# Wide dilated groups computed from stored tokens: key weights turned onto the queries, value weights applied last

### Which function is being tuned?

```python
DIL_GROUPS = ((128, 1), (512, 4), (2048, 16))      # (window, dilation), 4 heads of 128 each
h = rmsnorm(x, mix_norm_g[l])
proj = h @ w_in[l]                                 # sq, sk, sv: queries, keys, values of 12 heads
# group (window, dil): query t attends t, t-dil, ..., t-window
s = einsum('bnqrhe,bnkrhe->bnrhqk', qb, kk) * scale - slope/dil * (dil * step)    # masked outside the window
m = max(s); p = exp(s - m); den = sum(p)
o = einsum('bnrhqk,bnkrhe->bnqrhe', p / den, vv)
lse = m + log(den)
# the three groups of one head slot are mixed by their denominators
alpha = softmax(stack(lses), axis=0)
o_dil = sum(alpha[..., None] * stack(outs))
```

### Which lines change?

Group 0 (window 128) keeps its projections (now 258 tokens, `nk` and `nv`), with scores in one plain fp32 pass. For groups 1 and 2 no keys or values are projected. Their key weight tiles are transposed on PE (`kt`) and multiply the queries (`absorb`, "qp"); the result, 128 rows of x channels for each of 8 blocks, multiplies the raw x rows, only those tokens that a query's class (token number modulo 4 or 16) can attend. 1/rms of each token multiplies the scores, and again the probabilities. The x rows are turned so that tokens are on partitions, weighed by the probabilities, and the value weights (`wv`) multiply the 130 results. The three groups have separate softmaxes and are mixed by rows of maxima and denominators at the start of the differential heads. The splitting of x into h_hi and h_lo comes after the wide groups; own tokens get a load and a norm of their own at the start; memory projections, wide queries, turned keys and the weighing of them are interleaved; two of the four pairs of memory value tiles are put under the softmax of the wide groups. The rings hold 7 and 16 weight tiles (5 and 14 before). All low parts of weights are now made on POOL. The differential heads, gates and tail are otherwise as before.

```diff
+STEP_N, STEP_MID = GROUPS[2][1], GROUPS[1][1]
+SLOTS = S // STEP_N
+FAR_KEYS = 4 * SLOTS
...
+NEAR = DIL_N[0]
+NEAR_FIRST = DIL_FIRST[0]
...
+MID = (S - (POS_OWN - GROUPS[1][0])) // STEP_MID
+MID_FIRST = S // STEP_MID - MID
+MID_HALO = MID + 1
+WIDE_KEYS = STEP_MID * MID
+MID_COLS = OWN + 2 * DIL_H
...
+EARLY = ([("mk", n) for n in range(4)]
+         + [("q", 2, 0), ("q", 2, 1), ("mk", 4), ("q", 2, 2), ("q", 2, 3), ("mk", 5), ("kt", 2, 0), ("qp", 2, 0), ("mk", 6),
+            ("kt", 2, 1), ("qp", 2, 1), ("mk", 7), ("q", 1, 0), ("q", 1, 1), ("x_sums",), ("mv", 0), ("q", 1, 2), ("q", 1, 3),
+            ("kt", 1, 0), ("qp", 1, 0), ("mv", 1), ("kt", 1, 1), ("qp", 1, 1)])
+LATE_VALUES = [("mv", 2), ("mv", 3)]
...
+X_UNDER = {("q", 2, 0): 0, ("q", 2, 1): 1, ("mk", 4): 2, ("q", 2, 2): 3, ("mk", 5): 4, ("qp", 2, 0): 5, ("mk", 6): 6, ("qp", 2, 1): 7}
+X_SPREAD = ("mv", 0)
...
+            def turn_keys(g, pair):
+                for key in kt_keys(g, pair):
+                    tile, half = raw_tile(TILE["kt", g, key[2]]), key[3]
+                    pe.wait_ge(*loaded(TILE["kt", g, key[2]]))
+                    wait_bank(key)
+                    for i in range(4):
+                        last = pe.transpose(ps[:, FILL[key] % 2, i * P:(i + 1) * P], tile[:, 4 * half + i, :], idn[:, :])
+                    last.then_inc(pj_ready, 1)
+            def absorb(g, pair):
+                pe.wait_ge(pj_free, FILL["kt", g, 2 * pair + 1, 1] + 1)
+                for k in range(NK):
+                    no = qp_no(g, pair, k)
+                    if no >= 4:
+                        pe.wait_ge(*((qp_free_act, (no - 4) // 2 + 1) if no % 2 else (qp_free_dve, (no - 4) // 2 + 1)))
+                    for j in range(2):
+                        last = pe.matmul(ps[:, qp_bank(g, pair, k), j * Q:(j + 1) * Q], raw_tile(TILE["kt", g, 2 * pair + j])[:, k, :],
+                                         q_wide[:, g - 1, 2 * pair + j, :], start=True, stop=True)
+                    last.then_inc(qp_full, 1)
...
+            for item in EARLY:
+                if item[0] == "mk":
+                    if item[1] == 0:
+                        pe.wait_ge(mem_lo, NK)
+                    project(item, item, MEM, lambda k: mn_hi[:, k, :], lambda k: mn_lo[:, k, :])
+                elif item[0] == "q":
+                    pe.wait_ge(own_normed, 1)
+                    project_own(item, TILE[item])
+                elif item[0] == "kt":
+                    turn_keys(*item[1:])
+                elif item[0] == "qp":
+                    absorb(*item[1:])
...
+            pe.wait_ge(qp_free_dve, 2 * NK)
+            pe.wait_ge(qp_free_act, 2 * NK)
+            for k in range(NK):
+                pe.wait_ge(x_in[k], 16)
+            for a in range(4):
+                for k in range(NK):
+                    for r in range(4):
+                        c = 4 * a + r
+                        last = pe.matmul(ps[32 * r:32 * r + 32, SC, a * SLOTS:(a + 1) * SLOTS], qp_far[:, k, 32 * c:32 * c + 32],
+                                         far_tokens(x_raw[:, k, :], c), start=(k == 0), stop=(k == NK - 1),
+                                         tile_position=(0, 32 * r))
+            last.then_inc(wide_s, 1)
+            for k in range(NK):
+                for j in range(4):
+                    row = x_raw[:, k, :]
+                    tokens = mid_tokens(row, 2 + j, MID_FIRST - 1) if j < 2 else far_tokens(row, 12 + j)
+                    last = pe.matmul(ps[32 * j:32 * j + 32, SC + 1, 0:MID_HALO if j < 2 else SLOTS], q_edge[:, k, 32 * j:32 * j + 32],
+                                     tokens, start=(k == 0), stop=(k == NK - 1), tile_position=(0, 32 * j))
+            last.then_inc(wide_s, 1)
+            for r in range(4):
+                for k in range(NK):
+                    last = pe.matmul(ps[:, SC + 2 + r // 2, (r % 2) * MID:(r % 2 + 1) * MID], qp_mid[:, k, r * P:(r + 1) * P],
+                                     mid_tokens(x_raw[:, k, :], r), start=(k == 0), stop=(k == NK - 1))
+            last.then_inc(wide_s, 1)
+            def token_turn(i):
+                c, half = divmod(i, 2)
+                turn(token_key(i), [x_raw[:, 4 * half + k, c::NB] for k in range(4)])
+            token_turns = [lambda i=i: token_turn(i) for i in range(2 * NB)]
+            for item in LATE_VALUES:
+                mem_values(item[1], token_turns)
+            assert not token_turns
+            pe.wait_ge(wide_p, 4)
+            turn(("wide", 0), [pf2[:, b * 2 * P + A * P:b * 2 * P + (A + 1) * P] for b in range(2) for A in range(2)])
+            pe.wait_ge(wide_p, 8)
+            turn(("wide", 1), [pe2[:, s::2] for s in range(2)])
+            pe.wait_ge(wide_p, 9)
+            for i in range(2):
+                turn(("wide", 2 + i), [pm[:, r, s::2] for r in (2 * i, 2 * i + 1) for s in range(2)])
+            for k in range(NK):
+                cols, key = slice(k * P, (k + 1) * P), ("far", k)
+                if k == 0:
+                    pe.wait_ge(tb_free, TURN["wide", 0] + 1)
                 wait_bank(key)
-                values_by_token(pj(key, 2 * P), mn_hi, mn_lo, slice(j * P, (j + 1) * P), W_MEM + NK + 2 * v).then_inc(pj_ready, 1)
-
-            under = {1: mem_sums, 2: mem_rows_spread, X_SUMS: x_sums}
-            for n in range(2 * NK):
-                if n == 0:
-                    pe.wait_ge(mem_lo, NK)
-                if n < NK:
-                    project(("mk", n), W_MEM + n, mn_hi, mn_lo, everything)
+                out_ap = pj(key, HALF).rearrange("p (b c q) -> p b c q", b=2, c=NB)
+                for c in range(NB):
+                    last = pe.matmul(out_ap[:, :, c, :], by_token[:, c, cols], pT_far[:, c, :, :], start=True, stop=True)
+                last.then_inc(pj_ready, 1)
+                if k == 0:
+                    pe.wait_ge(tb_free, TURN["wide", 3] + 1)
+                for i in range(2):
+                    if k >= 2:
...
+                    pe.wait_ge(pj_free, FILL["far", NK - 1] + 1)
+                pe.wait_ge(mid_free, 2 * NK)
+                for h in range(DIL_H):
+                    key = ("wv", g, h)
+                    pe.wait_ge(*loaded(TILE[key]))
+                    wait_bank(key)
+                    for k in range(NK):
+                        last = pe.matmul(pj(key, Q), raw_tile(TILE[key])[:, k, :], (u_far if g == 2 else u_mid)[:, k, h, :],
+                                         start=(k == 0), stop=(k == NK - 1))
+                    last.then_inc(pj_ready, 1)
+            def stats_turn(name, g):
...
+                out_ap = bank(tb(key), Q)
+                for b in range(2):
+                    pe.matmul(out_ap, v_near[:, s, b, :], pT_near[:, s, b, :], start=(b == 0), stop=False, skip_group_check=True)
+                pe.matmul(out_ap[:, 0:HALO], v_near[0:2, s, 2, :], pT_odd[0:2, 32 * s:32 * s + HALO], start=False, stop=True,
+                          skip_group_check=True).then_inc(tb_full, 1)
+            for h in range(DIL_H):
+                project_own(("q", 0, h), TILE["q", 0, h])
+            pe.wait_ge(x_lo, NK)
+            stats = [lambda g=g, name=name: stats_turn(name, g) for g in (1, 2) for name in ("max", "den")]
+            for h in range(DIL_H):
+                project(("nk", h), ("nk", h), NEAR, lambda k: h_hi[:, k, NEAR_FIRST:], lambda k: h_lo[:, k, NEAR_FIRST:], [stats.pop(0)])
+            for h in range(DIL_H):
+                pe.wait_ge(pj_free, FILL["nk", h] + 1)
+                keys = k_near[:, h, HALO:]
+                last = pe.matmul(ps[:, SC + h // 2, (h % 2) * NEAR_OWN:(h % 2 + 1) * NEAR_OWN], q_near[:, h, HALO:Q], keys,
+                                 start=True, stop=True)
+            last.then_inc(near_s, 1)
...
-            for s in range(DIL_H):
-                n0 = W_DIL + 9 * s
-
-                pe.wait_ge(x_lo, NK)
-                steps = dil_steps(s - 1) if s else []
-                for key in dil_keys(s, 0, 2):
-                    project(key, n0 + key[2], h_hi, h_lo, dil_part(key)[1], steps)
-                    if key == ("dk", 0, 0, 0):
-                        x_rows_spread()
+            def tokens_of(h, first):
+                return lambda k: h[:, k, first:first + HALF]
+            for h in range(DIFF_H):
+                steps = diff_steps(h - 1) if h else [lambda: near_values(3)] + [lambda s=s: near_out(s) for s in range(1, DIL_H)]
+                project(("k", h, 0), ("k", h), HALF, tokens_of(h_hi, 0), tokens_of(h_lo, 0), steps)
+                project_own(("q", h), TILE["q", h])
+                project(("k", h, 1), ("k", h), HALF, tokens_of(h_hi, HALF), tokens_of(h_lo, HALF), steps)
...
+            dve.wait_ge(wide_s, 1)
+            for r in range(4):
+                rows = slice(32 * r, 32 * r + 32)
+                dve.tensor_tensor(by_turn(p_far[rows, :]), by_turn(ps[rows, SC, 0:FAR_KEYS]), far_rstd(rows, r),
+                                  ALU.mult).then_inc(wide_scaled, 1)
```

(110 more changed lines are left out.)

1064 lines of the change are left out of this document (670 added, 394 removed).

### What did one profiled run look like?

How to read it: one execution, slowest core, us unless ns; L and a number is a source line. 1 busy time by engine, 2 the same in 40 slices (tenths; PEclk the granted TensorE clock), 3 DMA queues, 4 the chain that set the end, 5 groups by cost and what they waited for, 6 DMA issues and landing times.

```text
span 869.2 us, 12820 instructions; the slowest of 8 cores (821.3 to 869.2 us)
## 1 busy us (share of the span) xinstructions
PE 823.3 (95%) x5424; PEld 754.1 (87%) x5424; DVE 415.2 (48%) x695; ACT 214.1 (25%) x409; POOL 239.5 (28%) x127
## 2 busy tenths in 40 slices
PE   3878889999999999999999999999998999999997
PEld 3878878989998988888898798888997979999996
DVE  3875542343453453554654654644221232455566
ACT  4741110311311311322122121222100112323333
POOL 4924532333333333300600600400100000534343
PEclk9987878888899999999999999999998888888889
DMA  8943831141042051301301301200699965777780
GB/s 268 302 126 119 284 98 49 30 141 49 1 149 69 6 164 49 98 2 49 97 1 49 98 1 49 97 26 20 199 303 331 321 231 178 234 253 262 284 264 28
DMA packets 33257, 116.92 MB, mean 135 GB/s; under 512 B 3504, under 2 KB 5936, under 8 KB 32688
## 3 DMA queue, kind: packets, MB, share of 16 engines
q1 hardware_dynamic: 32336, 110.98, 39.4%
q10 hardware_dynamic: 864, 5.12, 1.6%
HBM read 113.46 MB, written 2.62 MB: 134 GB/s over the span
## 4 chain that ended last, share of the span: by engine, by line
PE 81%; DVE 8%; issue 3%; DMA 3%; SPq 2%; ACT 2%; POOL 1%; DVEq 0%; POOLq 0%; ACTq 0%
PE ps L907 16%; PE ps L609 10%; PE ps L611 10%; PE ps L610 10%; PE ps L627 7%; PE ps L686 5%; PE ps L688 4%; PE ps L687 4%; PE ps L641 3%; PE ps L737 2%; DMA tail_raw<-w_stream 1%; DVE k_lo L1030 1%; PE ps L758 1%; DVE attn L1056 1%; PE ps L837 1%
## 5 line engine op out<-in xcount | busy, mean ns | idle before, releaser
L609 PE MATMUL ps<-h_hi,w_hi 128*128 128x512 f32 (+3 forms) x448 | 171.7, 383 | 3.7 <-DVE k_rows L1020 2.9
L611 PE MATMUL ps<-h_hi,w_lo 128*128 128x512 f32 (+3 forms) x448 | 164.1, 366 | 0.0
L610 PE MATMUL ps<-h_lo,w_hi 128*128 128x512 f32 (+3 forms) x448 | 164.0, 366 | 0.0
L558 POOL TENSOR_TENSOR w_lo<-raw,w_hi 128x1024 fp32r<-128x1024 f32 x51 | 134.5, 2641 | 24.5 <-ACT w_hi L1427 21.3
L556 POOL TENSOR_SCALAR w_hi<-raw 128x1024 fp32r<-128x1024 f32 x39 | 44.0, 1129 | 337.0 <-PE ps L611 147.7
L907 PEld LDWEIGHTS ps<-xg,tail_raw 128*128 128x128 f32 x832 | 112.4, 217 | 1.5
L907 PE MATMUL ps<-xg,tail_raw 128*128 128x130 f32 x832 | 113.1, 303 | 0.0
L609 PEld LDWEIGHTS ps<-h_hi,w_hi 128*128 128x128 f32 x448 | 90.5, 202 | 16.3 <-DVE k_rows L1020 4.1
L611 PEld LDWEIGHTS ps<-h_hi,w_lo 128*128 128x128 f32 x448 | 90.5, 202 | 10.8
L610 PEld LDWEIGHTS ps<-h_lo,w_hi 128*128 128x128 f32 x448 | 90.7, 203 | 8.7
L686 PE MATMUL ps<-w_hi,h_hi 128*128 128x256 f32 x256 | 74.0, 289 | 0.7
(11 more groups left out here) (209 smaller groups left out, 1311.9 us busy)
## 6 DMA issues: line engine op xcount, KB each, us to landing
tail_raw<-w_stream SPq DMA_DIRECT2D x102, 512.0 KB, 6.4
raw<-w_stream SPq DMA_DIRECT2D x92, 512.0 KB, 5.4
x_rows<-x SPq DMA_DIRECT2D x8, 512.0 KB, 12.0
attn<-mem SPq DMA_DIRECT2D x2, 512.0 KB, 7.4
mem_keys<-attn ACTq DMA_DIRECT2D x1, 1024.0 KB, 10.1
mem_values<-attn ACTq DMA_DIRECT2D x1, 1024.0 KB, 12.2
mk<-mem_keys SPq DMA_DIRECT2D x1, 1024.0 KB, 21.6
mv<-mem_values SPq DMA_DIRECT2D x1, 1024.0 KB, 20.3
```

The costliest lines, as they stand in the source:

```text
L558: pool.tensor_tensor(lo, raw_tile(n), hi.bitcast(F32), ALU.subtract).then_inc(w_ready, 1)
L609: pe.matmul(out_ap, w_hi[:, place, k, :], hi[:, k, cols], start=(k == 0), stop=False)
L610: pe.matmul(out_ap, w_hi[:, place, k, :], lo[:, k, cols], start=False, stop=False)
L611: last = pe.matmul(out_ap, w_lo[:, place, k, :], hi[:, k, cols], start=False, stop=(k == NK - 1))
```

### How long did it take before?

| what | value |
|---|---|
| time, two runs | 868.97 and 875.23 us (median 872.1) |
| the profiled execution | 871.01 us, its slowest core (core 2) spans 869.2 us |
| PE busy | 823.3 us, 95% of the span |
| DVE, ACT, POOL busy | 415.2, 214.1, 239.5 us |
| 0 to 80 us: PE busy, clock | 55.63 us; 1.00 to 40 us, then 0.83 and 0.82 |
| 120 to 200 us: PE busy, clock | 78.72 us, 0.80 |
| 200 to 280 us: PE busy, clock | 79.78 us, 0.90 |
| 280 to 480 us: PE busy, clock | 197.91 us, 1.00 |
| 600 to 700 us: PE busy, clock | 95.52 us, 0.93 |
| 700 to 870 us: PE busy, clock | 161.99 us, 0.83 |
| DMA | 116.92 MB; 262 and 330 GB/s in the first two 20 us, 66 GB/s from 120 to 360 us |

### What was expected?

PE was taken to bound the kernel where the change acts (busy 95% of the span). From 872 us, 88 us less PE work and 30 us of new waits gave 814 us; predicted 815 us, range 780 to 855.

### Did it help?

The kernel now needs 6.4% less time.

The changed kernel takes 809.1 us (median of 11 runs) against 872.0 us for the kernel before (10 runs). The ratio is 0.936, 95% interval 0.927 to 0.946, but this set by itself leaves the verdict open (unclear). A later set of runs settles it: 812.2 us against 866.3 us, ratio 0.940 (0.935 to 0.945), faster. The ratios leave out runs in which some cores ran at a lower granted clock than the others, and the profiled run of the kernel before is such a run (median clock 0.931 on cores 0 to 3, 0.965 on cores 4 to 7). By the ratios the fall is 6.0 to 6.4%, some 53 to 55 us, and not the 62.9 us between the two medians.

What follows compares the result with a forecast made beforehand.

Steps and rivals of the forecast that it cites:

- PE work falls by 88 us: Dilated stage on PE: 206 us of work removed (51.5 us per slot), 118 us added, so 88 us less.
- 384 plain fp32 passes of 130 columns, 48 us: Added PE work: absorbing the queries, mid weighing and late value weights, at 0.124 us a pass, 48 us.
- the removed sum: PE work taken out: wide key and value projections, scores, output product and transposes, 51.5 us per slot, 206 us in all.
- 512 narrower passes, between half and all of that price, 45 us: Added PE work: scores on stored tokens and far weighing, at half to all of a 130-column pass's price, 45 us.
- the other side: Slower outcome: strided narrow passes at 0.25 us or more (65 us more), PE idle another 30 us, near 909 us; chance 0.04.
- 180 transposes, 20 us: Added PE work: about 180 transposes, costing 20 us.
- New waits, 30 us: PE waits given back by the new order at wide softmax, split of x and first stage: estimated 30 us.
- Three places: Where new PE waits were expected: wide softmax, late split of x, first stage's loads; 30 us together.
- the wide softmax: Now stands before its weighing with only two value pairs and the token turns under it; part of 30 us of waits.
- the late split of x: Split of x comes late with 16 us of value weights over it; part of 30 us of waits.
- asks more of the loads: First stage demands more of the loads, making PE wait; part of 30 us of new waits.

### Why the prediction held, and where its terms were off

It gave 815 us (780 to 855), 57 us less than 872, and the time is 809.1 us; by the ratio of the two kernels, 0.936, the fall is some 55 us. The main cause of the result is the one it named: PE work bound the kernel, and the keys and values of the two wide groups, projected for 642 and 1,024 tokens in four head slots, were the largest part of the dilated stage. This was shown by leaving out seven of eight channel blocks of those projections in the kernel before, and nothing else: at the same granted clock (0.90 and 0.91) the first differential scores start 110 us earlier, where the matmuls were priced at 132 us, and 23 us of new waits, most of them on DVE, make up the difference. That kernel took 762.0 us in its one run, against a median of 873.2 and a fastest run of 838.0 for the kernel before. The changed kernel replaces the projections by short products with the 130 own queries and the stored tokens, and reaches the first differential scores 56.0 us earlier.

- "PE work falls by 88 us": 206 us of projections, scores, transposes and output products out, 118 us of new work in. Measured up to the first differential scores: 78.5 us less PE busy, at a clock of 0.85 where the kernel before had 0.90. In a later run of the changed kernel, at 0.91, it was 89.7 us less; between two cores at 0.96 and 0.95 (the kernel before, and the changed kernel with its tail ring cut back to 14 tiles) it was 82.7 us less. So at least half of the missing 10 us goes with the clock, and at equal clock the sum was right within 6 us, though its parts were not.
- "384 plain fp32 passes of 130 columns, 48 us" at 0.124 us each. They took 61.7 us (21.1 for weighing the turned keys, 20.7 for the mid weighing, 19.9 for the value weights), 0.161 each. The price had been read where the granted clock was 0.87; they ran between 66 and 257 us, where it was 0.67 to 0.84. This is the largest mis-sized term. The clock is not all of it: on a core with 0.96 from 80 us on, with the tail ring cut back to 14 tiles, they still took 53.5 us, and the mid weighing 0.138 us a pass at 1.00, where a pass of the query projections took 0.109. The removed matmuls of 512 columns were priced at a clock of 1.00 and ran partly at 0.80, so the removed sum was too small as well; that this hid most of the error is inferred from the sum and was not measured by parts.
- "512 narrower passes, between half and all of that price, 45 us": 49.6 us (mid scores 18.5, far weighing 17.9, far scores 8.3, halo scores 4.9). The sum was close and the parts were not: a mid pass of 160 columns cost 0.289 us, because its moving operand steps over three of four numbers (contiguous, 10.8 us in place of 18.5 for all of them), and a far pass only 0.032 us, as it loads 32 columns of weights and not 128 and goes to one of four groups of 32 columns of the array in turn (how much either gives was not separated). The price of 0.25 us for a strided pass, with which the other side was argued, was exceeded by the mid passes, but they are 64 of 512 and not all. That argument also had a slip: 512 passes at 0.25 us are 128 us, which is 83 us more than the 45 taken and not 65, so it would have ended near 927 us and not 909.
- "180 transposes, 20 us": the 128 of them that turn key tiles and x rows alone show 23.2 us busy, part of which overlaps the matmuls around them. Mis-sized, by an estimated 5 to 10 us if the other 52 cost what the prediction took for each (0.11 us).
- "New waits, 30 us": 22.5 us more PE idle up to the first differential scores. Three places were named. Under the wide softmax PE hardly waits at all (0.3 us): two pairs of value tiles and 64 token transposes cover it. Behind the late split of x it waits 6.5 us. The first stage is where the rest lies, 27.3 us of waits (8.9 us of waits of the old first stage, on low parts of weights and on the sums over x, are gone), and not because it "asks more of the loads" in the sense of bandwidth. ACT rounds a weight tile that has not landed before it squares the next x row; with the squares moved ahead of the rounding, and nothing else, the last gate pass came 19.7 us earlier on the slowest core (14 to 21 us over six cores). Moving 25 small table transfers out of the way of the weight tiles, without that, changed nothing (811.7 against 812.2 us). So the mechanism of this step was named too vaguely to find the fault.
- Not in the prediction at all: the tail. It took 10.6 us less in the profile. Some 3 us of that are the two extra tiles in the ring (197.6 to 198.8 against 199.8 to 202.4 us at a clock of 0.99), about 4 us show between the two kernels at that clock with equal rings and stay unexplained, and the rest goes with the granted clock (0.87 against 0.85). The differential heads took 3.9 us more. That the forecast landed 6 us from the time is in part luck, these terms cancelling: 10 us less saved on PE, 7 us fewer waits, 7 us gained behind.

### What carries over to other kernels?

Where few queries meet many stored tokens, the projections of the tokens can be moved onto the queries, and the gain can be priced from start-to-start distances in the trace; take both what goes and what comes at the granted clock of the stretch in which it runs. When an engine that is mostly idle is named as the releaser, follow the timeline back through its own waits before blaming it: an in-order engine that stands at one late operand delays everything behind it, also what has long been ready. Put work that others wait for ahead of work that waits for a transfer; moving the transfer alone only moved the wait here.

### What did the runs show of the hardware?

- Plain fp32 matmuls with 32 columns of weights, placed in the four column groups of the array in turn, took 0.03 us each (256 passes of 64 columns in 8.3 us busy); the far weighing, passes of as many columns but with 128-column weights, took 0.140 us each. The Trainium skill (TensorEngine Tiling (Array Packing), section "When to Use Tiling") names four-fold column tiling for 32 output columns; this agrees with the ratio of 4.3, where the strided reads of the far scores work against it. Their weight loads are shorter too (median 133 against 223 ns), and no run separates the two.
- The stride of the moving operand has a price on PE: a pass of 160 columns with a stride of four numbers took 0.289 us at a clock of 0.81 and 0.288 at 1.00, a contiguous one 0.169 and 0.141.
- Behind a pause of 3.7 us 32 passes took 5.47 us, at a granted clock of 0.69, in place of 3.74 at 1.00.
- From 160 to 200 us, with PE busy for 39 us or more of the 40, the granted clock was 0.81 on every core of the kernel after in the first profile, and 1.00 on every core in a later run of the same kernel. In the variant with 14 tail tiles it was 0.81 on cores 0 and 1 and 1.00 on cores 2 and 3 of the same die. In the tail, for the same instructions, it was 0.84 to 0.99 from one set of runs to the next; that moved the tail by 20 to 27 us (198.8 us at 0.99, 218.3 at 0.87, 225.9 at 0.84). Such a difference is larger than most edits, so a variant is to be compared within one set of runs on one chip, and its trace stage by stage at equal clock. The Trainium skill (TensorE: Matmul & The Clock Gate, section "Seeing it yourself") tells of a limit of 13/16 for a whole die once three of its cores run dense matmuls. The 0.81 agrees with the value; that two cores of a die had it and two did not, and that in another run all eight had 1.00, does not agree with the condition.
- 25 small transfers, nearly all strided, took 12.4 us of the sync queue to issue (34.8 to 47.3 us), 0.50 us each, ahead of the next weight tile.
